# The last network's output layer as seven products over thirteen strip pairs, from inner forms written out to memory

### Which function is being tuned?

```python
h = h + jnp.einsum('bsd,de->bse', merged, w_out[l])
m = _rmsnorm(h, norm_mlp_g[l])
hid = jnp.square(jax.nn.relu(jnp.einsum('bsd,df->bsf', m, w_mlp_in[l])))
h = h + jnp.einsum('bsf,fd->bsd', hid, w_mlp_out[l])
return _rmsnorm(h, norm_final_g)
```

### Which lines change?

From pair 3 on, the inner and the output layer no longer alternate. First all thirteen pairs make their inner tiles (only pair 2's output product still lies between pairs 3 and 4), in eight rotating PSUM banks where there were three. VectorE forms three more tiles for each pair (the differences t1, t3, t2) and t4 from h21; SyncE stores all seven 128x512 forms of a pair to device memory. Beside them the pair's 256 rows of the output weights are loaded, VectorE makes their four sums, and those are stored too. Then the output product of the thirteen pairs is done as seven products, each with four row tiles of 512 tokens summed in PSUM over all thirteen pairs: 7 x 13 = 91 steps of 12 matmuls. Each step fetches one weight block and one form; ScalarE makes the high part of both, GpSimd the low part of the weights, VectorE that of the form. After each of the seven products VectorE adds its four tiles to one or two quarters of `acc`, or to a kept sum. The four steps that end the last product are done tile by tile. The final norm's first half is placed beside product 5 (counted from 0), its second half at the end; it takes the row tiles in the order 4 to 7, 0 to 3.

```diff
@@ -129,6 +129,11 @@
...
+    def again(self, name, old, count):
+        self.made[name] = self[old]
+        self.core.counted[name] = count
...
@@ -4121,13 +4122,38 @@
...
     FREES = ("c21", "c11", "c12", None, "u2", "u3", "u4")
+    READ = (None, "u2", "u3", "u4", "c11", "c12", "c21")
     READY = {1: 12, 6: 16}
...
+    def product_number(self, p, n):
+        return 7 * (p - self.FIRST - 1) + n
+    def in_bank(self, p, n):
+        return self.c.ps[:, n % 3 if p == self.FIRST else self.product_number(p, n) % 8, :]
+    def in_free(self, pe, p, n):
+        if p == self.FIRST:
+            super().in_free(pe, p, n)
+            return
+        before = self.product_number(p, n) - 8
+        if before >= 0:
+            self.bank_read(pe, self.FIRST + 1 + before // 7, before % 7)
+        elif before < -5:
+            self.summed(pe, self.FREES[n], self.FIRST)
+        else:
+            pe.wait_ge(self.sig["added"], self.sig.at("added", self.tiles))
+    def bank_read(self, pe, p, n):
+        if n:
+            self.summed(pe, self.READ[n], p)
+        else:
+            self.first_kept(pe, p)
     def hh(self, j):
...
@@ -4167,23 +4193,6 @@
             self.feed.ends(u, tiles[-1][2])
...
-    def plan_last(self, h):
...
@@ -4213,23 +4222,6 @@
                 self.free(pe, n)
...
-    def tensor_last(self, pe, h, between):
-        for i, m, u, e, n in self.outs["last", h]:
-            self.feed.ready(pe, u)
-            if h == 0:
-                pe.wait_ge(self.sig["h_lo"], self.split(self.PAIRS - 2 + i))
-            if i == 0:
-                self.free(pe, n)
-            ins = self.products(pe, u, self.PAIRS - 2 + i, m, h, n, i == 0, i == 1)
-            if e:
-                ins.then_inc(self.sig["f_mm"], 1)
-            if i:
-                between(m)
...
@@ -4286,10 +4276,12 @@
...
         sig = self.sig
-        banks = [self.c.ps[:, i % 3, :] for i in range(7)]
+        banks = [self.in_bank(p, n) for n in range(7)]
         s1, u2, u3 = self.first_sum, self.second_sum, self.third_sum
...
         h11, h12, h21, h22 = (self.raw(2 * p + i, h) for i in range(2) for h in range(2))
+        t1, t2, t3 = self.down.apart
+        j = p - self.FIRST
...
@@ -4298,21 +4290,39 @@
...
+        def less(name, x, y, out):
+            self.summed(dve, name, p)
+            dve.tensor_tensor(out, x, y, ALU.subtract).then_inc(sig["summed"], 1)
         self.first_kept(dve, p)
         add(1, s1, u2)
         self.summed(dve, "u2", p)
         add(2, u2, u3)
         self.summed(dve, "u3", p)
+        self.down.stored(dve, j - 1)
         add(3, u3, h22)
         add(3, u2, u2)
         square("c22", h22)
         add(4, s1, h11)
         square("c11", h11)
+        if j:
+            self.down.sum_rows(dve, j - 1)
         add(5, u2, h12)
         square("c12", h12)
+        if p == self.PAIRS - 1:
+            for s in range(4):
+                self.down.lo(dve, s)
+        self.down.stored(dve, j)
+        less("h12", h12, h11, t1)
+        less("h12", h22, h12, t3)
+        less("t1", h22, t1, t2)
         add(6, u3, h21)
         square("c21", h21)
+        less("h21", h21, t2, h12)
+        if p == self.PAIRS - 1:
+            for s in range(4, 6):
+                self.down.lo(dve, s)
     def vector_out(self, dve, p):
...
+class Down:
...
+    PRODUCTS = (("a11", "b11"), ("a12", "b21"), ("s2", "t2"), ("a22", "t4"), ("s3", "t3"), ("s1", "t1"), ("s4", "b22"))
+    ADDS = (((0, 0),), ((0, 0),), ("kept", (0, 1)), ((4, 0),), ("kept", (4, 0), (4, 1)), ((4, 1), (0, 1)), ((0, 1),))
+    FORMS = ("b11", "t4", "b21", "b22", "t1", "t2", "t3")
+    W_FORMS = ("s2", "s3", "s4", "s1")
+    RAWS, PLACES, LAST = 6, 6, 4
...
+    def plan(self):
+        N = self.count
+        for i, (a, b) in enumerate(self.PRODUCTS):
+            for j in range(N):
+                row0 = 2 * P * (self.first + j)
+                if a in self.W_FORMS:
+                    n = self.W_FORMS.index(a)
+                    src = self.w_forms[j][:, n:n + 1, :]
+                else:
+                    src = col_strip(self.w, 512 * (a == "a22"), 0, rows=P, row0=row0 + P * (a != "a11"), width=512)
+                self.loads.append(len(self.feed.loads))
+                self.blocks.append(self.feed.plain(src, 1))
+        for s, u in enumerate(self.blocks):
+            i, j = divmod(s, N)
+            if i < 6 or j < N - self.LAST:
+                self.steps.append(self.feed.event())
+                self.feed.ends(u, self.steps[s])
+        for i in range(6):
+            for m in range(4):
+                self.tile_ends[i, m] = self.steps[N * i + N - 1]
+        for m in range(4):
+            self.tile_ends[6, m] = self.feed.event()
+        for u in self.blocks[-self.LAST:]:
+            self.feed.ends(u, self.tile_ends[6, 3])
+    def product(self, s):
+        return divmod(s, self.count)
+    def stored(self, eng, n):
+        if n > 0:
+            eng.wait_ge(self.sig["formed"], self.sig.at("formed", 32 * n))
+    def bank(self, i, m):
+        return self.c.ps[:, m if i % 2 else 4 + m, :]
+    def posts(self, i, m):
+        return sum(4 * len(a) for a in self.ADDS[:i]) + len(self.ADDS[i]) * (m + 1)
...
+    def load_rows(self, sp, j):
+        if j:
+            sp.wait_ge(self.sig["w_moved"], self.sig.at("w_moved", 32 * j))
+        src = self.w[2 * P * (self.first + j):2 * P * (self.first + j) + 2 * P, :].rearrange("(k p) n -> p k n", p=P)
+        sp.dma_start(self.w_slots.rearrange("p (k c) n -> p k (c n)", k=2), src).then_inc(self.sig["w_moved"], 16)
...
+    def sum_rows(self, dve, j):
+        r11, r21, r12, r22 = (self.w_slots[:, i, :] for i in range(4))
+        sig = self.sig
+        dve.wait_ge(sig["w_moved"], sig.at("w_moved", 32 * j + 16))
+        dve.tensor_tensor(r22, r21, r22, ALU.add).then_inc(sig["w_sum"], 1)
+        dve.tensor_tensor(r21, r11, r21, ALU.subtract).then_inc(sig["w_sum"], 1)
+        dve.wait_ge(sig["w_sum"], sig.at("w_sum", 4 * j + 1))
+        dve.tensor_tensor(r11, r22, r11, ALU.subtract).then_inc(sig["w_sum"], 1)
+        dve.wait_ge(sig["w_sum"], sig.at("w_sum", 4 * j + 3))
+        dve.tensor_tensor(r12, r12, r11, ALU.subtract).then_inc(sig["w_sum"], 1)
+    def store_rows(self, sp, j):
+        sp.wait_ge(self.sig["w_sum"], self.sig.at("w_sum", 4 * (j + 1)))
+        sp.dma_start(self.w_forms[j], self.w_slots).then_inc(self.sig["w_moved"], 16)
+    def store(self, sp, j, sums, b):
+        sp.wait_ge(self.sig["summed"], sums)
+        sp.dma_start(self.forms[j][:, 0:4, :], self.staged[b]).then_inc(self.sig["formed"], 16)
+        sp.dma_start(self.forms[j][:, 4:7, :], self.apart_all).then_inc(self.sig["formed"], 16)
...
+    def fetch_w(self, sp, s):
+        if s >= len(self.loads):
+            return
+        i, j = self.product(s)
+        if self.PRODUCTS[i][0] in self.W_FORMS:
+            sp.wait_ge(self.sig["w_moved"], self.sig.at("w_moved", 32 * (j + 1)))
+        self.feed.fetch(sp, self.loads[s])
+    def fetch(self, sp, s):
+        if s >= len(self.blocks):
+            return
+        i, j = self.product(s)
+        if s >= self.RAWS:
+            sp.wait_ge(self.sig["h_lo"], self.before + s - self.RAWS + 1)
+        sp.wait_ge(self.sig["formed"], self.sig.at("formed", 32 * (j + 1)))
+        src = self.forms[j][:, self.FORMS.index(self.PRODUCTS[i][1]), :]
+        sp.dma_start(self.raws[s % self.RAWS], src).then_inc(self.sig[f"form{s % self.RAWS}"], 16)
...
+    def hi(self, act, s):
+        if s >= len(self.blocks):
+            return
+        if s >= self.PLACES:
+            act.wait_ge(self.sig["f_mm"], self.steps[s - self.PLACES])
+        name = f"form{s % self.RAWS}"
+        act.wait_ge(self.sig[name], self.sig.at(name, 16 * (s // self.RAWS + 1)))
+        act.activation(self.places[s % self.PLACES][0], self.raws[s % self.RAWS], ACT.Copy).then_inc(self.sig["h_hi"], 1)
...
+    def lo(self, dve, s):
+        if s >= len(self.blocks):
+            return
+        hi, lo = self.places[s % self.PLACES]
+        dve.wait_ge(self.sig["h_hi"], self.before + s + 1)
+        dve.tensor_tensor(lo, self.raws[s % self.RAWS], hi.bitcast(F32), ALU.subtract).then_inc(self.sig["h_lo"], 1)
...
+    def tile(self, pe, s, m, first, last):
+        i, j = self.product(s)
+        hi, lo = self.places[s % self.PLACES]
+        wh, wl = self.feed.cubes(self.blocks[s])
+        for n, (w, x) in enumerate(((wh, hi), (wh, lo), (wl, hi))):
+            ins = pe.matmul(self.bank(i, m), w[:, 0, P * m:P * m + P], x, start=(first and n == 0), stop=(last and n == 2))
+        return ins
...
+    def tensor(self, pe, s):
+        i, j = self.product(s)
+        self.ready(pe, s)
+        for m in range(4):
+            if j == 0 and i >= 2:
+                self.posted(pe, i - 2, m)
+                if i == 2:
+                    self.first_kept(pe, m)
+            ins = self.tile(pe, s, m, j == 0, j == self.count - 1)
+        ins.then_inc(self.sig["f_mm"], 1)
+    def tensor_end(self, pe):
```

(232 more changed lines are left out.)

56 lines of the change are left out of this document (19 added, 37 removed).

### What does the profiler show before the change?

The page is one execution under the profiler, slowest core; times in us unless marked ns, Lnnn a source line. Parts: engine busy times, 40 slices in busy tenths (PEclk is TensorE's granted clock), DMA queues, the critical chain, the costliest instruction groups (busy, mean ns, idle before and its releaser), DMA issues.

```text
span 3462.0 us, 45820 instructions
## 1 busy us (share of the span) xinstructions
PE 3397.3 (98%) x18522; PEld 2742.4 (79%) x18522; DVE 1616.8 (47%) x2172; ACT 1271.8 (37%) x1936; POOL 1577.1 (46%) x1021
## 2 busy tenths in 40 slices
PE   7999999999999999999999999999999999999998
PEld 5888887777777878788888878888886888888886
DVE  7333325545434868655553443033273265444443
ACT  5333325344323555333332355233323352222224
POOL 2322124444422565766664654211122655666666
PEclk9999999999999999999999999999999999999999
DMA  4221123231235523111112333213343331111112
GB/s 119 75 62 56 56 62 96 75 104 43 85 123 179 173 79 107 59 55 55 52 49 82 93 116 120 67 57 96 99 136 101 123 102 43 58 54 54 49 52 88
DMA packets 375889, 290.32 MB, mean 84 GB/s; under 512 B 14561, under 2 KB 342113, under 8 KB 375553
## 3 DMA queue, kind: packets, MB, share of 16 engines
q1 hardware_dynamic: 345216, 241.26, 23.1%
q10 hardware_dynamic: 30464, 46.14, 3.9%
HBM read 238.96 MB, written 48.40 MB: 83 GB/s over the span
## 4 chain that ended last, share of the span: by engine, by line
PE 85%; DVE 4%; POOL 4%; ACT 3%; issue 2%; DMA 1%; SPq 0%; POOLq 0%; ACTq 0%; DVEq 0%
PE psum L1969 26%; PE psum L2587 14%; PE psum L276 14%; PE psum L2617 14%; PE psum L1587 5%; PE psum L1103 2%; PE psum L582 2%; POOL w_lo L1920 1%; PE psum L1634 1%; PE psum L1184 1%; ACT w_hi L1901 1%; POOL m_lo L2083 0%; PE psum L1624 0%; PE psum L1096 0%; PE psum L3235 0%
## 5 line engine op out<-in xcount | busy, mean ns | idle before, releaser
L1920 POOL TENSOR_TENSOR w_lo<-w_raw,w_hi 128x1024 fp32r<-128x1024 f32 (+1 forms) x239 | 573.7, 2400 | 1158.3 <-ACT w_hi L1901 1137.2
L1901 ACT ACTIVATE w_hi<-w_raw 128x1024 fp32r<-128x1024 f32 (+1 forms) x243 | 251.3, 1034 | 461.8 <-PE psum L1969 422.1
L276 PE MATMUL psum<-x_hi,w_hi 128*128 128x512 f32 x832 | 360.2, 433 | 7.2 <-ACT gate L320 3.8
L1969 PE MATMUL psum<-x_hi,w_hi 128*128 128x512 f32 x912 | 341.5, 394 | 2.5 <-DVE w_lo L1929 1.0
L1969 PE MATMUL psum<-x_hi,w_lo 128*128 128x512 f32 x912 | 336.8, 389 | 0.0
L1969 PE MATMUL psum<-x_lo,w_hi 128*128 128x512 f32 x912 | 336.8, 389 | 0.0
L276 PE MATMUL psum<-x_hi,w_lo 128*128 128x512 f32 x832 | 327.5, 394 | 0.0
L276 PE MATMUL psum<-x_lo,w_hi 128*128 128x512 f32 x832 | 326.1, 392 | 0.0
L2625 DVE TENSOR_TENSOR acc<-acc,psum 128x512 f32<-128x512 f32 x336 | 227.0, 685 | 187.5 <-PE psum L2617 187.5
L2487 POOL TENSOR_TENSOR w_lo<-w_raw,w_hi 128x512 fp32r<-128x512 f32 x131 | 183.3, 1399 | 148.2 <-ACT w_hi L2462 148.2
L1969 PEld LDWEIGHTS psum<-x_hi,w_hi 128*128 128x128 f32 x912 | 170.7, 188 | 42.5 <-issue 6.4
(11 more groups left out here) (737 smaller groups left out, 7807.3 us busy)
## 6 DMA issues: line engine op xcount, KB each, us to landing
w_raw<-in_w_in SPq DMA_DIRECT2D x105, 512.0 KB, 4.5
merge_raw<-gates ACTq DMA_DIRECT2D x48, 512.0 KB, 4.5
gates<-gate SPq DMA_DIRECT2D x32, 512.0 KB, 2.9
w_raw<-in_w_ffn_up SPq DMA_DIRECT2D x60, 256.0 KB, 3.0
w_raw<-in_w_ffn_up SPq DMA_DIRECT2D x24, 512.0 KB, 3.8
w_raw<-in_w_mlp_out SPq DMA_DIRECT2D x42, 256.0 KB, 2.7
w_raw<-in_w_mlp_in SPq DMA_DIRECT2D x34, 256.0 KB, 2.9
w_raw<-in_w_ple_gate SPq DMA_DIRECT2D x16, 512.0 KB, 4.2
```

What stands on the lines that cost most here:

```text
L276: last = pe.matmul(bank, w[:, k, :], x[:, k, half(h)], start=(k == 0 and j == 0), stop=(k == KT - 1 and j == 2))
L1901: act.activation(self.view(self.c.wh, i), self.view(self.c.wr, i), ACT.Copy).then_inc(self.sig["w_hi"], 1)
L1920: pool.tensor_tensor(self.view(self.c.wl, i), self.view(self.c.wr, i), self.view(self.c.wh, i).bitcast(F32), ALU.subtract).then_inc(self.s ...
L1969: last = pe.matmul(self.bank(t, h)[0:m, :], w[:, k, col:col + m], x(k)[:, 512 * h:512 * h + 512], start=(k == 0 and n == 0), stop=(k == nk ...
```

### How long did it take before?

| what | value |
|---|---|
| median of 3 runs | 3463.9 us (3462.42 to 3464.08) |
| profiled execution, its span | 3462.0 us |
| PE busy in the span | 3397.3 us (98%) |
| DVE, ACT, POOL busy in the span | 47%, 37%, 46% |
| mean DMA traffic | 84 GB/s |
| the chain that ended last | PE 85%, DVE 4%, POOL 4%, ACT 3%, issue 2%, DMA 1% |
| PE busy from 2900 to 3400 us | 500.00 us |

### What was predicted before the run?

TensorE alone was taken to bound the kernel, with the added work fitting beside it. Matmuls saved, 35.2 us, less 8 us given back, made 27 us saved: 3437 us, 3427 to 3458 in 8 of 10 cases.

### Did it help?

Run time went up by 1.2%.

The kernel became slower: 3506.5 us (median of 4 runs, 3505.6 to 3508.0) against 3463.2 before, a ratio of 1.0125, 95% interval 1.0112 to 1.0138. The forecast was 3437 us. The profiled execution spans 3504.0 us, before 3462.0. TensorE did the 156 matmuls less (18366 for 18522) and its busy time fell by only 14.5 us (3397.3 to 3382.8), since part of what remained ran at a lower clock; the rest of the loss is waiting.

The account below looks back on a forecast made before the run.

Parts of the forecast that it names:

- 8 had been allowed for: Whole kernel: time given back where the stages meet, at the first half's norm and at the last product, 8 us in all.
- The matmuls saved, 13 x 12 x 0.2257 = 35.2 us.: On TensorE's path: thirteen pairs' output product falls from 96 to 84 matmuls each, removing 35.2 us.
- VectorE's work for a pair fits, near 15 us, with the additions at 0.69 us each.: First stage: VectorE's PSUM additions, other operations and squares take near 15 us, within TensorE's 19.0 us a pair.
- The store, load, sum, difference, store chain is about 19 us long and only with contention reaches 22.: First stage: VectorE's in-order chain lasts about a pair; if contention stretches it to 22 us, twelve pairs lose 36 us.
- the way to a slower kernel: Strongest contrary case: VectorE's chain bounds the first stage, ending at 3472 us; chance of a slower kernel 0.07.
- DMA at about 77% of its rate fits.: First stage: about 5.0 MB a pair at 345 GB/s takes 14.6 us, beside TensorE's 19.0 us.
- Where the stages meet, 2 to 5 us.: Last pair to second stage: the first low part waits behind VectorE's chain, giving back 2 to 5 us.
- The first half's norm, 3.5 + 1 us.: Second stage: TensorE's sum waits on GpSimd's last addition, 3.5 us; the last product waits behind the scaling, 1 us.

### Why was the prediction wrong?

The kernel took 3506.5 us and not 3463.2 or less, above all because a strip pair in the first stage took 23.9 us (the mean of seven, from 3017 to 3184 us) where TensorE's matmuls need 19.0. The cause is VectorE's in-order work for a pair, closed into a loop by one DMA: store the forms, then load the next weight rows (8.95 us from issue to landing, behind 1.8 MB of stores), sum them, make the differences, store again, 23.6 us around. Two terms make it too long: the load waits behind the stores, and VectorE's additions of two SBUF tiles take up to 1.78 us, not 0.69, beside a working GpSimd. Taking both away restores 19.04 us a pair. With the load of the rows issued before the store, the same bytes and the same work, the kernel took 3466.0 us (40.5 less), and with the final norm's first half also spread over more steps 3454.0. From there it fell to 3436.7 us when VectorE's four weight sums were narrowed, and to 3435.9 when instead GpSimd's low parts were halved and VectorE kept all its work.

Where the time went can be counted in matmuls. A full 50 us hold 222. The kernel after runs 173 too few from 3000 to 3200 us, 109 too few in the 50 us where the stages meet and 56 too few in the 50 us around the norm; at 0.2257 us each that is an estimated 39, 25 and 13 us, some 76 in all, where 8 had been allowed for.

- *The matmuls saved, 13 x 12 x 0.2257 = 35.2 us.* Right: 156 fewer were run. With the load early, the norm spread and GpSimd's low parts halved the kernel took 3435.9 against 3464.6 us before, 28.7 us won.
- *VectorE's work for a pair fits, near 15 us, with the additions at 0.69 us each.* This step failed. The eight additions of two SBUF tiles were priced by a row whose operand lay in PSUM. With the load early, when VectorE and GpSimd both worked nearly all the time, they took 11.7 us for the eight (four differences 6.6, four sums 5.0; single ones from 0.68 to 1.78) where 8 x 0.69 = 5.5 had been put down; VectorE was busy 49.2 of 50 us once the DMA wait was gone, some 20 us for each 20.46 us pair. The profile before had the sign: its squares of one SBUF tile, 1.02 us on average, ran from 0.69 to 1.28 us, by whether GpSimd was working. The Trainium skill, page "SBUF — State Buffer", section "SBUF: two separate sides", states that a VectorE operation with two SBUF inputs and a GpSimd operation that reads SBUF take a shared pair of ports as an exclusive lock, so that one blocks the other fully. The traces agree on who slows whom: the operations went one for one, and PSUM additions stayed at 0.68. They don't show the full block: alone the two take 0.69 and 1.29 us, 1.98 one after the other, and side by side a pair of them took about 1.65.
- *The store, load, sum, difference, store chain is about 19 us long and only with contention reaches 22.* Right in kind, and it was named as the way to a slower kernel, at 3472 us with a chance of 0.07; wrong in size, 23.6 us. The 9 us of DMA had been counted. Five of the loop's eight SBUF additions ran at about 1.66 us; at 0.69 each they would take 4.9 us less, which leaves 18.7, an estimate that agrees with the forecast's 19. So the contention was the missing piece; it had been left as an "if", although the additions that it slows lie on that very chain.
- *DMA at about 77% of its rate fits.* Right: at 266 to 275 GB/s, with a DMA share of 0.77, TensorE had no gap. Bandwidth was not the limit; the place of one load behind the stores was one of the two causes.
- *Where the stages meet, 2 to 5 us.* It was 15.2, since VectorE had fallen behind by then: the first low parts of the second stage stand in its line behind one more load of weight rows, 5.1 us of idle VectorE, and the sums of these rows. With the load early it was 10.9, with VectorE relieved too at most 3.7.
- *The first half's norm, 3.5 + 1 us.* The wait for the sum was 10.6 us and the one after it 1.2. One low part and one addition had been counted; in fact four alternations of low part and addition followed each other, with ScalarE's squares in between. Spread over more steps, the wait was 0.7 us and the kernel 12.0 us faster.
- *Left out: what a wait does to the clock.* After 3.31 us of idle TensorE the next eight matmuls came 0.43 us apart instead of 0.226. The stretch 3014.4 to 3017.8 us of the kernel after has a granted clock of 0.51, its 1.2 GHz level, where the full stretches have 1.00; the page "TensorE: Matmul & The Clock Gate" of the Trainium skill, "What's actually happening", gives those two levels, and the trace agrees. Eight matmuls 0.2 us late make 1.6 us on top of such a gap, and seven of the nine waits in the first stage were of this kind, 2.8 to 3.8 us long.

Moving the load (40.5 us), spreading the norm (12.0) and narrowing the four sums (17.3) take off 69.8 us together, from 3506.5 to 3436.7. That this is the forecast's 3437 is partly luck: the kernels at 3436.7 and 3435.9 us leave out part of the computation and have the norm spread, which the predicted kernel had not. The fastest one that leaves nothing out took 3454.0 us.

### What carries over to other kernels?

Price an elementwise operation from a row with its own operands' places and with the same neighbour at work: an addition of two SBUF tiles beside a busy GpSimd cost about 1.66 us, one with an operand in PSUM 0.69. When matmuls are traded for additions and transfers, follow each in-order queue once around its loop; a load issued behind a store it doesn't depend on was worth 40 us here by being moved up. Shares of busy time of 80% on several engines at once are no proof of room, if the engines slow each other.

### What did the runs show of the hardware?

- VectorE and GpSimd both pay when they read SBUF side by side: VectorE's 128x512 addition of two SBUF tiles goes from 0.69 us to 1.66 to 1.78 when GpSimd works beside it throughout, GpSimd's operations from 1.29 to between 1.5 and 1.8. Halving the columns of GpSimd's low parts, with VectorE's work unchanged, brought VectorE from 49.2 to 39.5 busy us of 50, with more pairs done in them.
- A load of 1,024 KB took 8.9 us from issue to landing behind 1.8 MB of stores of the same issuer, and 4.8 us (median) when issued ahead of them.
- 256 KB loads of the inner weights, 2.9 us in the kernel before, took a median of 7.5 us from 2900 to 3100 us of the kernel after, without TensorE waiting for one: they were asked for far enough ahead.
